# Row order of the expert gate and up weights, and the column step of the turned token rows

## The chip, the cores and the metric

The kernel runs on one core of one Trainium2 chip. The metric is the device time of one execution in microseconds (us), lower is better. A time shown is the median of several runs; a profile is one more execution, whose own time is given beside it.

## The reference

One layer of a hybrid model over 528 tokens (16 learned meta tokens and 512 real ones), width 1024, all float32: an mLSTM branch and a sparse attention branch, then a mixture of experts. The change touches the last part alone:

```python
scores = jax.nn.sigmoid((hf @ w_router).astype(jnp.float32))
...
_, idx = lax.top_k(jnp.where(in_group, sel_score, -jnp.inf), TOPK_EXPERTS)
...
for e in range(N_EXPERTS):
    he = jax.nn.silu(hf @ w_gate[e]) * (hf @ w_up[e])
    y = y + combine[:, e:e + 1] * (he @ w_down[e])
```

There are 16 experts, two of them chosen per token. `w_gate[e]` and `w_up[e]` are 1024 x 512, `w_down[e]` is 512 x 1024.

## The kernel before

The first 440 us of the span hold the layer norm, the projections, both branches and the output product. Then each token is routed, and for each expert a list of at most 128 token rows is made. An expert takes these steps:

- GpSimd gathers the rows of its list from DRAM into `xg` (128 rows on the partitions, 1024 columns, two buffers).
- TensorE turns them (`tokens`, L1548 to L1553): eight transposes of 128 columns each. In each of them the 128 columns of `xg` are the stationary operand, loaded by LDWEIGHTS, and the identity is the moving one. In the profile's names they read `wide<-ident,xg`: the moving operand stands first behind the arrow, the stationary one second.
- ScalarE and VectorE split the turned rows into a high and a low part in float32r (`xe_hi`, `xe_lo`).
- The weights come in six units of 1 MB per expert, 2048 float32 per partition: units 0 and 1 are the upper and lower 512 rows of `w_gate`, 2 and 3 those of `w_up`, 4 and 5 two column halves of `w_down`. SyncE issues one DMA per unit, in a fixed order, into 12 buffers `m_raw`; a buffer is filled again once VectorE has read it (the semaphore `m_lo_ready`). ScalarE rounds a unit into `m_hi`, VectorE makes `m_lo` from the rest, three buffers of each.
- TensorE multiplies (`m_unit`, L1537): four groups of contraction rows per unit, three matmuls of 512 columns each (high by high, high by low, low by high). The gate and up results go through `gate` and `hid`, are turned (`hidden`, L1559) and meet the down weights.
- ScalarE puts the result into `ye`, and GpSimd scatters its rows to DRAM.

The order on each engine is written out by hand. Expert 0's rows are turned ahead of its products, expert 1's behind them, and in the loop over experts 1 to 14 (`expert_pe`) the rows of the next expert are turned between the up and the down products. That makes 16 bursts of eight transposes (L1552). The last expert's result is kept on chip; the others are read back and added, and the closing layer norm follows. A second copy of the turning code (L1657) belongs to a branch that runs only when an expert has more than 128 tokens.

What the contraction order has to keep: row p of a weight group k must meet the turned column that lies on partition p. The order of rows inside the sum is otherwise free.

Of the kernel before, what the change touches and what calls it, by code (L numbers as in the profile page):

```python
# [19 lines left out]
P = 128  # L20
# [65 lines left out]
def build(nc, a, onehot, router_const, entries, no_token, slot_numbers, out, h_dram, table_row, negm_row, table_dram, h1_dram, list_dram, y_dram, zero_rows):  # L86
    w_in = a["w_in"][0].rearrange("(c p) n -> p c n", p=P)
    with ExitStack() as ctx:  # L88
        base = 16640

        def at(name, shape, dtype, kb):
            return nc.alloc_sbuf_tensor_at(name, shape, dtype, offset=base + int(kb * 1024))
# [10 lines left out]
        def little(name, shape, dtype=F32):  # L103
            nonlocal small_at
            n = int(np.prod(shape[1:])) * (2 if dtype in (BF16, F16) else 4)
            t = at(name, shape, dtype, small_at)
            small_at += -(-n // 32) * 32 / 1024
            assert small_at <= 62, small_at
            return t

        ident = little("ident", [P, P])
# [88 lines left out]
        rows = at("rows", [P, 3, T], F32, A0 + 128)  # L200
# [44 lines left out]
        xg = [at(f"xg{i}", [P, D], F32, x) for i, x in enumerate((24, 48))]  # L245
# [26 lines left out]
        wide = [ctx.enter_context(nc.psum_tensor(f"wide{i}", [P, 1024], F32)) for i in range(2)]  # L272
# [99 lines left out]
        def expert_unit(e, part):  # L372

            if part < 4:
                w = a["w_gate" if part < 2 else "w_up"][0]
                half = w[bass.ds(e, 1), (part % 2) * (D // 2):(part % 2 + 1) * (D // 2), :]
                return half.rearrange("o (k p) n -> p (o k) n", p=P)
            half = a["w_down"][0][bass.ds(e, 1), :, (part % 2) * (D // 2):(part % 2 + 1) * (D // 2)]
            return half.rearrange("o (k p) n -> p (o k) n", p=P)

        def is_last(n, j):

            return isinstance(j, int) and MR * j + n == MU * NE - 1
# [31 lines left out]
        def _(sp):  # L415
# [77 lines left out]
            def m_load(e, part, slot):  # L493
                sp.dma_start(m_raw[slot][:, :].rearrange("p (c n) -> p c n", c=4), expert_unit(e, part)).then_inc(m_loaded[slot], 16)
# [637 lines left out]
        def _(pe):  # L1132
            def take(b):

                pe.wait_ge(q["block_out"], max(b - 1, 1))
                return bank[b % 2]
# [31 lines left out]
            def by_token(outp, u, m, n, lo, hi):  # L1168

                wh, wl = has(u)  # L1170
                for k in range(KC):
                    mm = product(outp, (hT_hi[:, k, lo:hi], hT_lo[:, k, lo:hi]),
                                 (wh[:, k, m:m + n], wl[:, k, m:m + n]), k == 0, k == KC - 1)
                return mm

            pe.wait_ge(q["const_done"], 1)
            for i in range(TT):
                pe.wait_ge(q["xn_ready"], i + 1)
                for c in range(KC):
                    mm = nc.tensor.transpose(bank[c][:, i * P:(i + 1) * P], xn[:, i, c * P:(c + 1) * P], ident[:, :])  # L1180
# [4 lines left out]
            for c in range(KC):  # L1185
                mm = nc.tensor.transpose(bank[0][:, c * META:(c + 1) * META], xm[0:META, c * P:(c + 1) * P], ident[0:META, 0:META])
# [4 lines left out]
            def first_unit(pair, m, k, half):  # L1191

                lo = half * HALF
                return product(pair[:, 512 * half:512 * half + HALF], (wh0[:, k, m:m + P], wl0[:, k, m:m + P]),
                               (hT_hi[:, k, lo:lo + HALF], hT_lo[:, k, lo:lo + HALF]), k == 0, k == KC - 1)
# [5 lines left out]
            for k in range(2, KC):  # L1201
                pe.wait_ge(q["lo_x"], lo_turn(k))
                first_unit(low[0], 0, k, 0)
                mm = first_unit(low[0], 0, k, 1)
                if k == KC - 1:
                    mm.then_inc(q["block_done"], 1)
                for kk in range(4) if k == 3 else (k,) if k > 3 else ():
                    first_unit(low[1], R, kk, 0)
                    mm = first_unit(low[1], R, kk, 1)
# [26 lines left out]
            for i in range(TT):  # L1236
                mm = nc.tensor.transpose(bank[3][:, i * R:(i + 1) * R], cT[:, META + i * P:META + (i + 1) * P], ident[:, :])
# [6 lines left out]
            for i in range(TT):  # L1244
                mm = nc.tensor.transpose(bank[2][:, 448 + 8 * i:456 + 8 * i], smallT[64:72, META + i * P:META + (i + 1) * P], ident[64:72, 64:72])
# [34 lines left out]
            for n in range(2):  # L1280
                by_token(bank[3][:, 256 * n:256 * (n + 1)], 8 + n, 0, 256, 0, P)
                for t2 in range(2):
                    o = take(B_V + 2 * n + t2)
                    for t in range(2):
                        lo = META + (2 * t2 + t) * P
                        mm = by_token(o[:, t * 256:(t + 1) * 256], 8 + n, 0, 256, lo, lo + P)
# [10 lines left out]
            for i in range(TT):  # L1297
                mm = nc.tensor.transpose(bank[2][:, 340 + 4 * i:344 + 4 * i], rows[64:68, 0, META + i * P:META + (i + 1) * P], ident[64:68, 64:68])
# [6 lines left out]
            for h in range(MH):  # L1305
                mm = nc.tensor.matmul(bank[4][32 * h:32 * h + 32, :], kT[:, h, 0:32], qT[:, h, META:T], start=True, stop=True)
            mm.then_inc(q["st_done"], 1)
            for h in range(MH + 1):
                if h < MH:
                    if h:  # L1310
                        pe.wait_ge(q["w_ready"], h + 1)
                    for j in range(TT):
                        o = bank[5][:, :] if j == 0 else bank[6][:, 0:384] if j == 1 else bank[7][:, 0:256] if j == 2 else bank[7][:, 256:384]
                        mm = nc.tensor.matmul(o, kT[:, h, META + j * P:META + (j + 1) * P], qT[:, h, META + j * P:T], start=True, stop=True)
# [4 lines left out]
                if h:  # L1319
                    g = h - 1  # L1320
                    pe.wait_ge(q["w_ready"], h + 1)
                    for i in range(TT):
                        if i % 2 == 0:
                            o = take(B_NUM + 2 * g + i // 2)
                        oo = o[:, (i % 2) * (P + 1):(i % 2 + 1) * (P + 1)]
                        nc.tensor.matmul(oo, dw_meta[:, i * P:(i + 1) * P], v_ext[:, TT, g, :], start=True, stop=False)
                        for j in range(i + 1):
                            lo = DOFF[j] + (i - j) * P
                            mm = nc.tensor.matmul(oo, dw[:, g % 2, lo:lo + P], v_ext[:, j, g, :], start=False, stop=(j == i))
# [9 lines left out]
            for h in range(MH):  # L1339
                pe.wait_ge(q["hn_ready"], TT * (h + 1))  # L1340
                for i in range(TT):
                    mm = nc.tensor.transpose(bank[4 + h][:, i * P:(i + 1) * P], num[:, i, h, 0:P], ident[:, :])
# [57 lines left out]
            for n in range(2 * TT):  # L1400
# [23 lines left out]
                for pl in range(2):  # L1424
# [3 lines left out]
                    for j in range(qb + 1):  # L1428
                        for i in (2 * pl, 2 * pl + 1):
                            h = 4 * g + i  # L1430
                            mm = nc.tensor.matmul(place(i), v_h[:, j, h * AD:(h + 1) * AD], pT[:, j, i, :], start=False, stop=(j == qb))
# [9 lines left out]
            for half in range(2):  # L1441
                for br in range(2):
# [4 lines left out]
                    for i in range(4):  # L1447
# [4 lines left out]
                        o = bank[4 + i if br == 0 else i][:, :]  # L1452
                        for k in range(4):
                            mm = product(o, (wh[:, k, i * P:(i + 1) * P], wl[:, k, i * P:(i + 1) * P]),
                                         (xh[:, k, :], xl[:, k, :]), k == 0, k == 3)
# [77 lines left out]
            for j in range(TT):  # L1533
                mm = nc.tensor.matmul(bank[1][:, TT * NE:(TT + 1) * NE], ones_b[:, :], chosen[:, j, :], start=(j == 0), stop=(j == TT - 1))
# [13 lines left out]
            def tokens(slot, count):  # L1548

                pe.wait_ge(gathered[slot], count)  # L1550
                for c in range(KC):
                    mm = nc.tensor.transpose(wide[1][:, c * P:(c + 1) * P], xg[slot][:, c * P:(c + 1) * P], ident[:, :])  # L1552
                mm.then_inc(q["xe_done"], 1)  # L1553

            def hidden(e):
# [21 lines left out]
            for i in range(TT):  # L1577
                mm = nc.tensor.matmul(bank[3][:, 0:2], slots[0][:, i, :], facts[:, i, 0, :], start=(i == 0), stop=(i == TT - 1))
            mm.then_inc(q["router_done"], 1)
            pe.wait_ge(q["chosen_ready"], 3)  # L1580
            for e in range(2):
                for i in range(TT):
                    mm = nc.tensor.matmul(bank[2][:, 2 * e:2 * e + 2], slots[e][:, i, :], facts[:, i, e, :], start=(i == 0), stop=(i == TT - 1))
# [48 lines left out]
            for half in range(2):  # L1632
                for c in range(2):
                    mm = nc.tensor.transpose(bank[3 - half][:, c * P:(c + 1) * P], hid[:, (2 * half + c) * P:(2 * half + c + 1) * P], ident[:, :])
# [4 lines left out]
            for i in range(TT):  # L1639
                mm = nc.tensor.matmul(bank[7][:, 0:1], last_sel[:, i, :], e_weight[:, i:i + 1], start=(i == 0), stop=(i == TT - 1))  # L1640
# [4 lines left out]
            for k in range(4):  # L1645
                pe.wait_ge(q["hd_lo_ready"], NE + k // 2)
                mm = product(bank[4][:, :], (hd_hi[:, k, :], hd_lo[:, k, :]), (wh[:, k, :], wl[:, k, :]), k == 0, k == 3)
# [4 lines left out]
            with pe.If(over > P):  # L1652
                pe.wait_ge(q["yl_lo_ready"], 2)
                with pe.Fori(0, LISTS - NE) as w:
                    pe.wait_ge(q["o_gathered"], w * 16 + 16)
                    for c in range(KC):
                        mm = nc.tensor.transpose(wide[1][:, c * P:(c + 1) * P], xg[0][:, c * P:(c + 1) * P], ident[:, :])  # L1657
                    mm.then_inc(q["o_pe"], 1)
                    pe.wait_ge(q["o_act"], w * 4 + 1)
                    pe.sem_inc(q["passed"], 1)  # L1660
                    pe.wait_ge(q["o_loaded"], w * 96 + 96)
                    for part in range(4):
                        for k in range(4):
                            kk = k + 4 * (part % 2)
                            mm = nc.tensor.matmul(bank[part // 2][:, :], o_xe[:, kk, :], m_raw[part][:, k * 512:(k + 1) * 512], start=(kk == 0), stop=(kk == KC - 1))
                    mm.then_inc(q["o_pe"], 1)
                    pe.wait_ge(q["o_dve"], w + 1)
                    for c in range(F // P):
                        mm = nc.tensor.transpose(bank[3][:, c * P:(c + 1) * P], hid[:, c * P:(c + 1) * P], ident[:, :])
                    mm.then_inc(q["o_pe"], 1)  # L1670
                    pe.wait_ge(q["o_act"], w * 4 + 3)
                    for half in range(2):
                        for k in range(4):
                            mm = nc.tensor.matmul(bank[4 + half][:, :], o_hd[:, k, :], m_raw[4 + half][:, k * 512:(k + 1) * 512], start=(k == 0), stop=(k == 3))
                    mm.then_inc(q["o_pe"], 1)
                pe.wait_ge(q["o_act"], 4 * (LISTS - NE))
                pe.wait_ge(q["o_dve"], LISTS - NE + 4)
# [617 lines left out]
```

## Time and profile before

| | |
|---|---|
| median of 3 runs | 781.41 us (780.54 to 782.89) |
| profiled execution: its own time | 780.1 us |
| its span | 777.7 us |
| granted TensorE clock over the span | 0.981 of full speed |
| weights of the experts | 96 units of 1 MB |
| 1 MB weight DMAs, from issue to landing, median | gate 9.1, up 8.5, down 9.8 us |

The span is the time from the first to the last instruction. It is 2.4 us shorter than the execution's own time. Busy times are sums of an engine's instruction durations. A matmul of 512 columns is shown with a duration of 0.39 us, but the next one starts 0.23 us later, since they are pipelined; so distances between starts, not durations, say what TensorE costs.

### The profile page before, as it was taken

What the parts mean: (1) busy time and instruction counts of PE and PEld (TensorE: products, weight loads), DVE (VectorE), ACT (ScalarE), POOL (GpSimd) and SP (SyncE); (2) the same over time, 40 slices, a digit from 0 to 9 for tenths busy, and PEclk for the clock granted to TensorE, in tenths of its full rate; (3) what the DMA queues carried; (4) which work ended last, traced back from release to release, by engine and by line L of the source; (5) the groups of instructions that cost most, each with busy time, mean ns of one, the idle gap of its engine ahead of it and who ended that gap; (6) DMA issues with size and microseconds to landing.
All of it is one profiled execution on the core that took longest, in us unless ns stands there. A gap on an engine that the chain in (4) does not pass through costs nothing. (4 is left out here: it accounts for less than half of the span.)

```text
span 777.7 us, 10958 instructions
## 1 busy us (share of the span) xinstructions
PE 733.2 (94%) x4039; PEld 599.0 (77%) x4039; DVE 595.8 (77%) x830; ACT 428.8 (55%) x511; POOL 80.4 (10%) x120
## 2 busy tenths in 40 slices
PE   3899999999999999999999678999999999999995
PEld 3877999987777777878888556888888888888872
DVE  6977999796764445523766789899989889989988
ACT  5643343345555445742220515878777887888755
POOL 6010000000110000000001111111111211122002
PEclk9999999999999999999999969999999999999998
DMA  9665223420462111342279946999999999999163
GB/s 263 171 218 182 94 61 103 163 70 1 149 248 95 56 55 55 109 163 93 70 199 405 316 158 228 349 382 398 399 400 387 409 395 400 396 402 391 49 238 152
DMA packets 105106, 172.46 MB, mean 222 GB/s; under 512 B 20944, under 2 KB 41744, under 8 KB 104876
## 3 DMA queue, kind: packets, MB, share of 16 engines
q1 hardware_dynamic: 94928, 152.84, 55.3%
q0 software_dynamic: 4608, 12.92, 4.2%
q10 hardware_dynamic: 5532, 6.20, 2.5%
q8 instruction: 24, 0.39, 0.2%
q14 instruction: 14, 0.11, 0.0%
HBM read 161.58 MB, written 21.10 MB: 235 GB/s over the span
## 5 line engine op out<-in xcount | busy, mean ns | idle before, releaser
L2012 DVE TENSOR_TENSOR m_lo<-m_raw,m_hi 128x2048 fp32r<-128x2048 f32 x95 | 214.9, 2289 | 28.4 <-ACT m_hi L1005 27.9
L1005 ACT ACTIVATE m_hi<-m_raw 128x2048 fp32r<-128x2048 f32 x95 | 179.0, 1917 | 22.3 <-PE low L1148 21.8
L1146 PE MATMUL low<-m_hi,xe_hi 128*128 128x512 f32 x256 | 103.4, 404 | 1.1 <-DVE xe_lo L2088 0.6
L1148 PE MATMUL low<-m_hi,xe_lo 128*128 128x512 f32 x256 | 100.4, 392 | 0.0
L1147 PE MATMUL low<-m_lo,xe_hi 128*128 128x512 f32 x256 | 100.3, 392 | 0.0
L1146 PE MATMUL low<-hT_hi,w_hi 128*128 128x512 f32 (+1 forms) x240 | 94.4, 393 | 3.1 <-DVE hT_lo L1743 1.8
L1707 DVE TENSOR_TENSOR w_lo<-raw,w_hi 128x2048 fp32r<-128x2048 f32 x28 | 64.3, 2295 | 38.3 <-ACT w_hi L732 38.2
L1147 PE MATMUL low<-hT_lo,w_hi 128*128 128x512 f32 (+1 forms) x240 | 92.1, 384 | 0.0
L1148 PE MATMUL low<-hT_hi,w_lo 128*128 128x512 f32 (+1 forms) x240 | 91.5, 381 | 0.0
L732 ACT ACTIVATE w_hi<-raw 128x2048 fp32r<-128x2048 f32 x28 | 53.5, 1910 | 16.5 <-PE wide L1148 8.3
L1146 PEld LDWEIGHTS low<-m_hi,xe_hi 128*128 128x128 f32 x256 | 48.4, 189 | 14.3 <-DVE m_lo L2012 3.1
L1148 PEld LDWEIGHTS low<-m_hi,xe_lo 128*128 128x128 f32 x256 | 48.4, 189 | 10.5
L1147 PEld LDWEIGHTS low<-m_lo,xe_hi 128*128 128x128 f32 x256 | 48.6, 190 | 9.2
L1146 PEld LDWEIGHTS low<-hT_hi,w_hi 128*128 128x128 f32 x240 | 45.8, 191 | 12.7 <-issue 2.3
L1148 PEld LDWEIGHTS low<-hT_hi,w_lo 128*128 128x128 f32 x240 | 45.8, 191 | 8.9
L1147 PEld LDWEIGHTS low<-hT_lo,w_hi 128*128 128x128 f32 x240 | 45.8, 191 | 8.3 <-issue 0.2
L1146 PE MATMUL wide<-m_hi,hd_hi 128*128 128x512 f32 x128 | 51.2, 400 | 0.0
L1148 PE MATMUL wide<-m_hi,hd_lo 128*128 128x512 f32 x128 | 50.0, 391 | 0.0
L1147 PE MATMUL wide<-m_lo,hd_hi 128*128 128x512 f32 x128 | 49.9, 390 | 0.0
L1146 PE MATMUL wide<-hT_hi,w_hi 128*128 128x264 f32 x128 | 36.9, 288 | 1.1 <-ACT relu L813 1.0
L1147 PE MATMUL wide<-hT_lo,w_hi 128*128 128x264 f32 x128 | 36.3, 283 | 0.0
L1148 PE MATMUL wide<-hT_hi,w_lo 128*128 128x264 f32 x128 | 36.2, 283 | 0.0
(412 smaller groups left out, 1401.6 us busy)
## 6 DMA issues: line engine op xcount, KB each, us to landing
m_raw<-in_w_gate SPq DMA_DIRECT2D x32, 1024.0 KB, 9.1
m_raw<-in_w_up SPq DMA_DIRECT2D x32, 1024.0 KB, 8.5
m_raw<-in_w_down SPq DMA_DIRECT2D x31, 1024.0 KB, 9.8
raw<-in_w_in SPq DMA_DIRECT2D x19, 1024.0 KB, 6.0
raw<-in_w_out SPq DMA_DIRECT2D x4, 1024.0 KB, 5.0
y<-y_dram SPq DMA_DIRECT2D x8, 512.0 KB, 6.4
table_dram<-table_row ACTq DMA_DIRECT2D x1, 2624.0 KB
strips<-table_dram SPq DMA_DIRECT2D x8, 264.0 KB, 4.2
```

Of the source, the lines that this page charges most:

```text
L732: nc.scalar.activation(w_hi[:, u % SPL, :], raw[:, u % RAW, :], ACT.Copy).then_inc(q["hi_ready"], 1)
L1005: nc.scalar.activation(m_hi[n % MS][:, :], (m_spare if is_last(n, j) else m_raw[slot])[:, :], ACT.Copy).then_inc(q["m_hi_ready"], 1)
L1146: nc.tensor.matmul(outp, lh, rh, start=first, stop=False)
L1147: nc.tensor.matmul(outp, lh, rl, start=False, stop=False)
L1148: return nc.tensor.matmul(outp, ll, rh, start=False, stop=last)
L1707: v.tensor_tensor(w_lo[:, u % SPL, :], raw[:, u % RAW, :], w_hi[:, u % SPL, :].bitcast(F32), ALU.subtract).then_inc(q["lo_ready"], 1)
L2012: v.tensor_tensor(m_lo[n % MS][:, :], (m_spare if is_last(n, j) else m_raw[n % MR])[:, :], m_hi[n % MS][:, :].bitcast(F32), ALU.subtract). ...
```

## The change

The DMA that fetches a gate or up unit takes the 512 weight rows in another order. Before, partition p received rows p, 128+p, 256+p and 384+p: four pieces of 2 KB. Now it receives rows 4p to 4p+3, which lie together: 8 KB. The down units stay as they were. So that the same rows meet, the turned columns are picked to match: transpose c of a burst took columns 128c to 128c+127 of `xg`, and now takes column 512(c//4) + 4x + c%4 for x from 0 to 127, which is a step of four float32, or 16 bytes. Number, kind and order of all instructions are the same on every engine.

```diff
@@ expert_unit
-                return half.rearrange("o (k p) n -> p (o k) n", p=P)
+                return half.rearrange("o (p k) n -> p (o k) n", p=P)
             half = a["w_down"][0][bass.ds(e, 1), :, (part % 2) * (D // 2):(part % 2 + 1) * (D // 2)]
             return half.rearrange("o (k p) n -> p (o k) n", p=P)
+
+        def row_chunk(rows, c):
+
+            return rows[:, :].rearrange("s (h x k) -> s h k x", h=2, k=4)[:, c // 4, c % 4, :]
@@ tokens
-                    mm = nc.tensor.transpose(wide[1][:, c * P:(c + 1) * P], xg[slot][:, c * P:(c + 1) * P], ident[:, :])
+                    mm = nc.tensor.transpose(wide[1][:, c * P:(c + 1) * P], row_chunk(xg[slot], c), ident[:, :])
@@ the branch for an expert with more than 128 tokens
-                        mm = nc.tensor.transpose(wide[1][:, c * P:(c + 1) * P], xg[0][:, c * P:(c + 1) * P], ident[:, :])
+                        mm = nc.tensor.transpose(wide[1][:, c * P:(c + 1) * P], row_chunk(xg[0], c), ident[:, :])
```

## Rows read from the trace of the kernel before

**Rows 1.** Windows: busy us per engine, TensorE clock, DMA share, GB/s.

```profile
440.00:480.00 40.00, 28.63 (x185) 21.06 (x185) 35.13 (x88) 12.78 (x13) 4.89 (x3) 0.74 0.55 188
...
560.00:600.00 40.00, 40.00 (x189) 32.96 (x188) 35.84 (x20) 32.16 (x23) 6.28 (x8) 1.00 1.04 395
```

**Rows 2.** Waits between 480 and 720 us: total, times, longest.

```profile
ACT m_hi L1005 <- PE low L1148: 16.4, 27, 0.8
...
PEld low L1146 <- DVE m_lo L2012: 3.1, 13, 0.2
```

**Rows 3.** Waits of SyncE's DMA queue, 380 to 740 us.

```profile
SPq L494 <- DVE m_lo L2012: 229.7, 83, 22.6
```

**Rows 4.** The tile m_raw, 480 to 720 us.

```profile
L1005 ACT ACTIVATE m_hi<-m_raw x81: 1902/1918/1928, 481.2 to 717.3; 128x2048 fp32r<-128x2048 f32 x81
...
DMA to landing us min/median/max: 5.1/9.1/10.9
```

**Rows 5.** DMA queues, 560 to 640 us: packets, MB, share of 16 engines.

```profile
q1 hardware_dynamic: 14322, 28.44, 93.7%
q0 software_dynamic: 1296, 3.34, 10.5%
```

**Rows 6.** Timeline of TensorE around two bursts of the loop.

```profile
564.93 0.39 PE L1148 MATMUL low<-m_hi,xe_lo 128*128 128x512 f32 x1
...
565.17 1.03 PE L1552 MATMUL wide<-ident,xg 128*128 128x128 f32 x8
...
565.96 0.48 PE L1146 MATMUL wide<-m_hi,hd_hi 128*128 128x512 f32 x1
...
582.97 1.03 PE L1552 MATMUL wide<-ident,xg 128*128 128x128 f32 x8
```

**Rows 7.** Line L1552, all 128 transposes: duration in ns, min/median/max.

```profile
L1552 PEld LDWEIGHTS wide<-ident,xg x128: 138/140/230, 459.1 to 726.0; 128*128 128x128 f32 x128
L1552 PE MATMUL wide<-ident,xg x128: 270/272/421, 459.5 to 726.1; 128*128 128x128 f32 x128
```

**Rows 8.** Timeline near the end: weight loads for a matmul of one column.

```profile
750.46 0.97 PEld L1640 LDWEIGHTS wide<-e_weight,last_sel 128*128 128x128 f32 x8
```

**Rows 9.** VectorE reductions: one with a step of 128 bytes, two contiguous.

```profile
L2030 DVE TENSOR_REDUCE wsum<-low x1: 423/423/423, 417.1 to 417.1; 128x32 f32<-128x256 f32 x1
...
443.31 0.25 DVE L2064 TENSOR_REDUCE grp<-pairs 128x16 f32<-128x96 f32 x1
443.60 0.17 DVE L2068 TENSOR_REDUCE tmp_r<-grp 128x4 f32<-128x16 f32 x1
```

**Rows 10.** Timelines of the first two bursts, with ScalarE and VectorE behind the second.

```profile
459.52 1.84 PE L1552 MATMUL wide<-ident,xg 128*128 128x128 f32 x8
461.08 1.68 PE L1592 MATMUL low<-m_hi 128*128 128x512 f32 x6
...
480.29 1.02 ACT L1046 ACTIVATE xe_hi<-wide 128x1024 fp32r<-128x1024 f32 x1 [5.21 <-PE wide L1552]
...
482.95 0.49 PE L1146 MATMUL low<-m_hi,xe_hi 128*128 128x512 f32 x1 [0.56 <-DVE xe_lo L2088]
```

**Rows 11.** Gathers and scatters: issue in the loop, and landing between 560 and 640 us.

```profile
567.72 0.98 POOL L641 DMA_INDIRECT xg<-h_dram,now_source  x1 [0.79 <-POOL now_source L638]
574.53 1.01 POOL L648 DMA_INDIRECT y_dram<-ye,now_result  x1 [0.89 <-POOL now_result L645]
...
DMA to landing us min/median/max: 6.7/7.0/7.3
...
DMA to landing us min/median/max: 6.5/6.6/6.6
```

**Rows 12.** Timeline of ScalarE: first split of expert weights, and GpSimd's first gather.

```profile
442.14 1.90 ACT L1005 ACTIVATE m_hi<-m_raw 128x2048 fp32r<-128x2048 f32 x1
...
451.87 1.21 POOL L655 DMA_INDIRECT xg<-h_dram,source_row  x1 [13.19 <-DVE source_row L2130]
```

## The prediction

> **What bounds the kernel now.** I read the windows first. From 480 to 720 us, where the experts run, every window looks like the one of [rows 1]: TensorE is busy for all of its 40 us at the full clock, and the DMA engines' share is 1.04. So two resources look full at once, and the question is which of them sets the pace. The timeline of TensorE gives the period: a burst of transposes starts at 565.17 and the next at 582.97, so an expert takes 17.80 us [rows 6]. It can be built up from TensorE alone. The 72 matmuls of 512 columns start 0.2265 us apart, which makes 16.31 us; twelve transposes (eight of L1552, four of L1559) at 0.108 us make 1.30 us; a pause for `m_lo` is the rest. The pauses are 3.1 us in 13 times over 240 us, 0.24 us an expert [rows 2]. Together 17.85 us. TensorE is the bound.
>
> The DMAs follow it. In the list of waits ScalarE's splitting of a weight unit waits for TensorE's matmuls (16.4 us in all), and no row there has it waiting for a load [rows 2]. SyncE in turn waits for `m_lo`, that is for free buffers, for 229.7 us [rows 3]. A unit lands 9.1 us after its issue at the median and 10.9 us at the most [rows 4]. A buffer's turn is 12 units, two experts or 35.6 us, so about 24 us are left between landing and use. The traffic, though, is close to full: 28.44 MB of weights and 3.34 MB of gathers and scatters in 80 us take 93.7 and 10.5 % of the engines [rows 5].
>
> In the routing stage from 440 to 480 us TensorE is busy for 28.63 us of 40 and the DMA share is 0.55 [rows 1]. It waits there for VectorE's lists and for the first gather. The first weight split starts at 442.14 with no wait in front, and the first gather at 451.87 when its list is ready [rows 12]; neither waits for a weight load.
>
> **The change, part by part: the loads.** 64 units, gate and up of 16 experts, arrive in pieces of 8 KB instead of 2 KB. The bytes are the same. The packet time now: 93.7 % of 16 engines for 80 us is 1199 us of engine time for 28.44 MB, 23.7 GB/s each. With fewer pieces that rate can rise by an amount that no row shows. Bounds: nothing, or that the weights' share falls in proportion to a fixed cost per piece. Either way the time gained is hidden behind 24 us of slack per unit, since TensorE's pace asks for the loads. I cost it at nothing. Should that cover be gone, because larger pieces slow the loads, it takes a sustained loss of rate: demand is 397 GB/s on average in that stage, and the share is at its top, so each per cent of slower weight traffic would cost 0.18 us an expert once the 24 us are used up; over 15 experts they absorb 24/267 or 9 %. I put no cost here.
>
> **The gathers.** They share the engines with the 8 KB pieces and could land later. A gather is issued at 567.72 and its rows are turned two bursts later, at 600.8, so 33 us for a landing of 7.0 us. A scatter is issued at 574.53 and lands 6.6 us later, and GpSimd's next work comes with the burst at 582.97 [rows 6, 11]. Both can double without a cost. Nothing.
>
> **The transposes.** This is the part on the critical path. A burst has eight starts in 1.03 us, and the last lasts 0.272 us, so the gap is (1.03 − 0.272)/7 = 0.108 us [rows 6, 7]. What sets this gap? Eight loads of the same size for a matmul of one column take 0.97 us, of which the last is 0.19: (0.97 − 0.19)/7 = 0.111 us [rows 8]. With next to nothing to multiply the gap is the same, so the weight load sets it: 128 columns in 0.108 us, 0.84 ns a column. The new step falls exactly on it: one column per 16 bytes instead of four. No row shows a weight load with a step, so I bound its cost from both sides. A gain is excluded, since the same columns have to be read.
>
> Lower bound, nothing: the nearest row with a step is VectorE's reduction of 256 elements at a step of 128 bytes, in 0.423 us. Contiguous reductions take 0.17 us for 16 elements and 0.25 us for 96, that is 1.0 ns an element, so 256 contiguous ones would take 0.17 + 0.24 = 0.41 us [rows 9]. Here the step costs nothing at 1.0 ns an element (from PSUM, on another engine). Upper bound: the contiguous matmuls read 16 bytes, four columns, in 4/512 of 0.2265 us, 1.77 ns [rows 6]. If 16 bytes cannot be had faster than that, a load of 128 columns takes 0.226 us and the gap doubles.
>
> In between I choose nothing. A weight load asks for a column each 0.84 ns, close to the 1.0 ns at which the step was free; and 1.77 ns is only what the matmul asks for, not shown to be a limit. It is the weaker of the two arguments by no wide margin.
>
> The Trainium skill speaks against the change (SBUF — State Buffer, section "Door 1: The DMA port swizzle"): SBUF has lines of 16 bytes, at least two hits per line are needed for full bandwidth, and each access to a new line pays a penalty. A step of four float32 has one hit per line. The page gives no size, so by it the sum would be that of the first rival below; no weight load of this trace has a step, so the trace neither agrees nor differs.
>
> **The sum.** 780.1 us of the profiled execution (span 777.7 and 2.4 around it) + 0 for loads + 0 for gathers + 0 for transposes = 780.1. The median of the runs lies 1.3 us above the profiled execution, so 781.4 us as it would be timed.
>
> **Rivals.** *The step doubles the gap* (slower, chance 0.24). The first load of a burst, 0.226 us, still fits under the matmul before it (0.24 us from 564.93 to 565.17); the seven gaps grow by 0.226 − 0.108 = 0.118, 0.83 us a burst. Fourteen bursts in the loop have TensorE working on both sides, and all of it is carried: 11.6 us. The burst at 459.52 runs at the lower clock (a gap of (1.84 − 0.42)/7 = 0.20 us) with TensorE's own work behind it: about 1.5 us. Behind the second burst TensorE waits for `xe_lo` until 482.95, and of its 0.83 us some 0.5 arrive there, since ScalarE starts at 480.29 [rows 10]. Sum 13.6 us, time 795.0. For it: the upper bound. Against it: VectorE's free step. It decides from 0.02 us a gap on: about 112 gaps times 0.02 is 2.3 us, 0.3 %.
>
> *A part of it* (slower, 0.07): gap 0.14 to 0.18, 4 to 8 us, 785 to 790. *More than double* (slower, 0.04): each column costs what four do now, so a gap of 0.43 us; then the first load no longer hides either, (7 × 0.32 + 0.2) × 15 is 37 us, time about 820.
>
> *Large pieces starve the gathers or the last loads* (slower, 0.03). It decides once a scatter lands more than 8.4 us after its issue (574.53 to 582.97), and costs that excess per expert; a landing of 10 us would give 15 × 1.6 = 24 us, 805.
>
> *Lighter DMA traffic helps elsewhere* (faster, 0.07). The places would be the routing stage and the end, where transfers are on the path. No weight load is waited for there, so I see 0 to 1 us, and only an unseen contention between loads and engines could give 3 us, 778.
>
> That the change doesn't do what it says, so that the 8 KB are cut into 2 KB pieces again, alters nothing in the sum; only the packet counts would tell.
>
> **How the numbers follow.** About 0.3 %, 2.3 us, is what a measurement of this kernel can tell from no change. No cost at all has a chance of 0.55, time 781.4. Faster: 0.07. Slower: 0.24 + 0.07 + 0.04 + 0.03 = 0.38. The likeliest case alone has the range 780 to 783. The range given reaches from 779.6 to 796.5: below it lies most of the faster case (0.06), above it the large losses (0.07) and a little of the doubling.
>
> **What the profile after would show.** The bursts of L1552 in the loop: still 1.03 us, or 1.8 for the doubling, with LDWEIGHTS of 138 to 140 ns or some 250. The period between bursts: 17.80 us, or 18.6. Gate and up packets: 64 units times 512 now; at 8 KB the main queue would have about 24,600 fewer of its 94,928, and its share of the engines would fall below 93.7 % in the window of 560 to 640. ScalarE's splits should still wait for TensorE alone. The prediction is wrong if the gap of the transposes grows, or if a wait for a load or a scatter turns up in the loop.

## The result, and the profile after

The changed kernel takes 783.34 us (median of 20 runs, 781.83 to 784.85); beside it the kernel before takes 781.69 us (20 runs, 780.3 to 784.74). The ratio is 1.0018 with a 95 % interval of 1.001 to 1.0027: slower by 0.18 %, which is 1.4 us (the two medians lie 1.65 us apart), clear of noise and inside the 0.3 % that the prediction counted as no change.

The loads did what was asked. This is the page of the changed kernel (the queue's packets, MB and share of 16 engines, over the whole span), and under it the tile m_raw and the queues in the windows of [rows 4, 5]:

```profile
q1 hardware_dynamic: 70352, 152.84, 54.0%
...
m_raw<-in_w_gate SPq DMA_DIRECT2D x32, 1024.0 KB, 7.2
```

```profile
DMA to landing us min/median/max: 5.0/7.5/9.0
```

```profile
q1 hardware_dynamic: 6942, 28.17, 90.7%
q0 software_dynamic: 1296, 3.34, 10.5%
```

The main queue has 24,576 packets fewer than its 94,928 of before, the number for pieces of 8 KB (64 units of 128 packets instead of 512). A unit lands after 7.5 us instead of 9.1, and the packets take 90.7 % of the engines instead of 93.7 for nearly the same traffic (28.17 and 28.44 MB). Not all of the 1.6 us is owed to the pieces: in the run below that keeps the old loads and has the step alone, a unit lands after 8.3 us. All of this is faster, and the kernel is slower.

The waits between 480 and 720 us show the same picture as [rows 2]: ScalarE's splits wait for TensorE and for no load, and TensorE's pauses are as before.

```profile
ACT m_hi L1009 <- PE low L1152: 16.5, 27, 0.8
...
PEld low L1150 <- DVE m_lo L2016: 2.9, 12, 0.3
```

So TensorE still sets the pace. Its timeline, to be read against [rows 6] (the changed code stands four lines lower, L1552 is now L1556):

```profile
585.42 0.39 PE L1152 MATMUL low<-m_hi,xe_lo 128*128 128x512 f32 x1
585.65 1.12 PE L1556 MATMUL wide<-ident,xg 128*128 128x128 f32 x8
586.53 0.48 PE L1150 MATMUL wide<-m_hi,hd_hi 128*128 128x512 f32 x1
```

A burst lasts 1.12 us instead of 1.03, and the matmul behind it starts 0.88 us after the burst's start instead of 0.79 (0.86 to 0.88 in other bursts of the loop). The line's own view gives the weight loads (duration in ns, min/median/max), for [rows 7]:

```profile
L1556 PEld LDWEIGHTS wide<-ident,xg x128: 196/209/230, 461.0 to 729.7; 128*128 128x128 f32 x128
L1556 PE MATMUL wide<-ident,xg x128: 270/283/421, 461.4 to 729.9; 128*128 128x128 f32 x128
```

The recorded duration of a load with the step has gone from 140 to 209 ns, but the gap between two transposes only from 0.108 to (1.12 − 0.284)/7 = 0.119 us: loads overlap the matmul before them, and a duration is not a pace. In the loop the bursts run from 496.01 to 729.03 us in 13 periods, 17.92 us each; before, from 493.98 to 725.37, it was 17.80.

The span itself is 781.8 us against 777.7. Of these 4.1 us, 1.9 have already arisen at the first burst (461.39 against 459.52). They aren't the change's: compared instruction by instruction, TensorE is 1.8 us late from 39 us of the span on, and the first load of an expert's weights is issued at 402.0 us. So the whole spans don't measure the change; the medians and the periods do.

### The profile page after: what moved, and what is told of

The parts are those of the page before. It is cut to its first block and busy times, and to the rows that moved or that the text cites. A ratio compares the mean times of both kernels' runs of the same rounds, so it can differ in the third digit from the quotient of the medians.

```text
span 781.8 us, 10958 instructions
## 1 busy us (share of the span) xinstructions
PE 734.9 (94%) x4039; PEld 601.0 (77%) x4039; DVE 596.0 (76%) x830; ACT 429.3 (55%) x511; POOL 77.1 (10%) x120
```

## The experiments

**One half alone: the loads.**

```diff
-                return half.rearrange("o (k p) n -> p (o k) n", p=P)
+                return half.rearrange("o (p k) n -> p (o k) n", p=P)
```

> The 8 KB loads alone; the transposes keep their contiguous columns, so rows of weights meet the wrong columns and the output is not the reference's. Theory A (the step of the transposes costs it all): time as before within 0.1 per cent, period between two bursts of the loop 17.80 us. Theory B (the larger pieces disturb TensorE or the scatters): +0.1 to +0.2 per cent, period about 17.9 us, scatters landing in some 8.3 us instead of 6.6.

Measured: 781.92 us beside 781.78, ratio 1.0005 (0.9996 to 1.0013). No difference that the times can tell; the interval alone would leave room for theory B's 0.1 %, and the period decides. It is the old one, 17.80 us over the 13 periods of the loop; two neighbouring bursts of its timeline lie 17.81 us apart and last 1.03 us:

```profile
567.17 1.03 PE L1552 MATMUL wide<-ident,xg 128*128 128x128 f32 x8
584.98 1.03 PE L1552 MATMUL wide<-ident,xg 128*128 128x128 f32 x8
```

The loads land after 7.5 us, as in the changed kernel. The scatters do get slower, as theory B supposed. This is the landing of the tile ye between 560 and 640 us, 6.5/6.6/6.6 before [rows 11]:

```profile
DMA to landing us min/median/max: 8.0/8.2/8.4
```

They carry no cost all the same: the period has not moved. So the scatters beside the larger pieces take longer, and the loads are shorter, and nothing waits for either.

**The other half alone: the step.**

```diff
-                    mm = nc.tensor.transpose(wide[1][:, c * P:(c + 1) * P], xg[slot][:, c * P:(c + 1) * P], ident[:, :])
+                    mm = nc.tensor.transpose(wide[1][:, c * P:(c + 1) * P], xg[slot][:, :].rearrange("s (h x k) -> s h k x", h=2, k=4)[:, c // 4, c % 4, :], ident[:, :])
```

> The step of four columns alone; weights in the old order, so the output is not the reference's. Theory A: the whole loss, +0.18 per cent (1.4 us), gap of the transposes 0.119 us instead of 0.108, period 17.9 us. Theory B: the burst is 0.08 us longer and nothing else, period 17.88 us at the most and the time +0.05 to +0.15 per cent.

Measured: 783.32 us, ratio 1.0020 (1.0009 to 1.0031), the whole of the loss. In its trace the loop's bursts run from 494.5 to 727.3 us, 13 periods of 17.91 us. The bursts:

```profile
566.14 1.12 PE L1552 MATMUL wide<-ident,xg 128*128 128x128 f32 x8
...
601.94 1.12 PE L1552 MATMUL wide<-ident,xg 128*128 128x128 f32 x8
```

The extra period of 0.11 us times 14 bursts is 1.5 us, 0.2 %: theory A, and period and median agree. Theory B isn't excluded by the time, whose interval reaches into its 0.05 to 0.15 %, but by the period, which is 0.03 us over what it allowed. The burst itself explains 0.08 of the 0.11: it has seven gaps, each 0.011 us longer. The starts of all 13 periods show the other 0.03 us spread over the matmuls between the bursts, some nanoseconds at a time; no wait in the list grew by it.

**A longer step.** The same edit with `h=1, k=8`, 32 bytes from column to column.

> A step of eight columns, 32 bytes, with the old weights (output not the reference's). Theory A1 (one new 16-byte line per column is the cost, however far): the same gap as with four, 0.119 us, and the same time. Theory A2 (the cost grows with the distance): a gap above 0.13 us and +0.4 per cent or more.

Measured: 782.68 us, ratio 1.0011 (1.0002 to 1.0019). The cost doesn't grow with the distance, so A2 falls. A1 falls too: it is smaller than with four. The times don't show that, their intervals overlap, but the burst and the period do. A burst lasts 1.05 us, a gap of (1.05 − 0.274)/7 = 0.111 us and not 0.119, and the period is 17.84 us and not 17.91. The line's view in the loop has loads of 192 ns and matmuls of 274, not 209 and 283:

```profile
L1552 PEld LDWEIGHTS wide<-ident,xg x112: 185/192/196, 496.9 to 729.7; 128*128 128x128 f32 x112
L1552 PE MATMUL wide<-ident,xg x112: 270/274/277, 497.1 to 729.8; 128*128 128x128 f32 x112
```

```profile
568.49 1.05 PE L1552 MATMUL wide<-ident,xg 128*128 128x128 f32 x8
```

**The disputed cost by itself.** Ahead of the second burst, extra work on rows that are there anyway; for each step a line of its own (shown: the first and the last group, both with step 1):

```diff
+            pe.wait_ge(gathered[1], 16)
+            for c in range(32):
+                nc.tensor.transpose(wide[1][:, c % 8 * P:(c % 8 + 1) * P], xg[1][:, c % 8 * P:(c % 8 + 1) * P], ident[:, :])
...
+            for c in range(16):
+                nc.tensor.matmul(bank[6 + c % 2][:, 0:256], ident[:, :], xg[1][:, 0:256], start=True, stop=True)
```

> The kernel before with extra work ahead of expert 1's burst: 32 transposes each with steps of 1, 2, 4, 8 and again 1 column from the same buffer, then 16 matmuls of 256 columns each whose moving operand has steps of 1, 2, 4 and again 1. Weight loads of TensorE: at steps 1 and 2 140 ns and a gap of 0.108 us, at 4 and 8 some 210 ns and 0.12 us if a new line per column is the cost; 2 would lie in between if every skipped byte counted. Moving operand: no change at step 2; at step 4 the gap stays (fp32 is fed slowly enough) or doubles if a line takes more than a column's time.

The timeline of TensorE, transposes with steps of 1, 2, 4, 8 and 1 (L1600 to L1608) and matmuls whose moving operand has steps of 1, 2, 4 and 1 (L1610 to L1616; a float32 matmul shows as two instructions). It is one execution, of 835.4 us, and only the spacing in it is used; the granted clock is 1.00 throughout:

```profile
479.62 3.66 PE L1600 MATMUL wide<-ident,xg 128*128 128x128 f32 x32
483.12 4.00 PE L1602 MATMUL wide<-ident,xg 128*128 128x128 f32 x32
486.95 4.04 PE L1604 MATMUL wide<-ident,xg 128*128 128x128 f32 x32
490.83 3.74 PE L1606 MATMUL wide<-ident,xg 128*128 128x128 f32 x32
494.40 3.66 PE L1608 MATMUL wide<-ident,xg 128*128 128x128 f32 x32
497.90 7.07 PE L1610 MATMUL wide<-xg,ident 128*128 128x256 f32 x32
504.81 7.41 PE L1612 MATMUL wide<-xg,ident 128*128 128x256 f32 x32
512.06 14.60 PE L1614 MATMUL wide<-xg,ident 128*128 128x256 f32 x32
526.48 7.09 PE L1616 MATMUL wide<-xg,ident 128*128 128x256 f32 x32
```

With the last instruction's duration taken off and 31 gaps, the transposes stand 0.1093 us apart at step 1, 0.1199 at 2, 0.1212 at 4, 0.1118 at 8 and 0.1093 again at 1. The moving operand is another matter: 0.216, 0.227 and 0.451 us for 256 columns at steps 1, 2 and 4. The same step of four that costs a weight load a tenth doubles a matmul's time. And step 2, with two columns to each 16 bytes, costs the weight load nearly as much as step 4, while step 8, with a new 16 bytes for each column, costs it a fifth of that: a new line per column is not what it pays for. Both guesses of the expectation for the weight load fail, and its doubling of the moving operand at step 4 came true.

The probe also corrects a reading of the prediction. At step 1, 256 moving columns take 0.216 us, so the 128 columns of the identity alone take 0.108 us. The prediction let the weight load alone set the gap of a burst; the moving side asks for the same time, so the two are level and a slower load isn't hidden behind it.

**Four times over.** Each burst is done four times in a row, with contiguous columns and, in the changed kernel, with the step:

```diff
-                for c in range(KC):
+                for c in [c % KC for c in range(4 * KC)]:
```

> The kernel before with every burst of eight transposes done four times over, columns contiguous: 24 more gaps of 0.109 us in each of 16 bursts. If TensorE carries all of them: 14 bursts of the loop give 14 x 2.62 = 36.7 us, the two before the loop some 5 us at the low clock and 1 to 2 us, so 823 to 826 us. Together with the next one it magnifies the cost of the step by four.

> The changed kernel with every burst done four times over. Theory A (each gap of the loop costs 0.0119 us more with the step, as the first probe showed, 0.1212 against 0.1093): 14 x 31 x 0.0119 = 5.2 us over the run with contiguous columns, and up to 0.5 us from the burst behind expert 0's products. Theory B (a fixed cost per burst or a chance difference): 1.4 us over it, as with one burst.

Measured: 826.15 us contiguous (ratio to the kernel before 1.0561, 1.0546 to 1.0577) and 829.35 us with the step (1.0598, 1.058 to 1.0616). The bursts in the two timelines, contiguous first:

```profile
561.33 3.65 PE L1552 MATMUL wide<-ident,xg 128*128 128x128 f32 x32
581.79 3.65 PE L1552 MATMUL wide<-ident,xg 128*128 128x128 f32 x32
```

```profile
561.87 3.99 PE L1556 MATMUL wide<-ident,xg 128*128 128x128 f32 x32
582.65 4.02 PE L1556 MATMUL wide<-ident,xg 128*128 128x128 f32 x32
603.49 3.99 PE L1556 MATMUL wide<-ident,xg 128*128 128x128 f32 x32
```

The period is 20.46 us with contiguous columns; with the step it is 20.78 and 20.84 in turn, 20.81 on the mean. So the step costs 0.35 us an expert where it cost 0.11 to 0.12 with one burst: it goes with the number of transposes, and 31 gaps, each 0.011 us longer, make 0.34. (This run has the 8 KB loads too, which cost nothing by themselves.) Over 14 bursts that is 4.9 us in the traces, near theory A's 5.2; the medians differ by 3.2 us, more than theory B's 1.4. The two ratios' intervals leave room from 0.2 to 5.5 us, so the times alone don't decide, and the timelines do. The contiguous run also shows the other half of the argument, that a burst on TensorE is carried in full: 24 more gaps of 0.109 make 2.62 us, and the period grew by 20.46 − 17.80 = 2.66. The time, 826.15 us, lies at the upper end of the 823 to 826 expected.

**More steps.** A second probe of the same kind, again one execution (840.75 us) of which only the spacing is used; its granted clock is 1.00 too.

> 24 transposes each of one column set at steps 1, 2 (from column 0 and 1), 3, 4 (from 0 and 3), 5, 6, 7, 8 (from 0 and 5), then 12 matmuls of 128 columns each with a moving operand at steps 1, 2, 3, 4, 5, 8. Theory A (steps that revisit the same few positions of a longer line cost): even steps 2, 4, 6 at 0.12 us, odd ones near 0.11, 8 at 0.112. Theory B (any step costs the same 0.01 us): all of 2 to 7 at 0.12. Moving operand: a jump only once each column needs a new 16-byte line, so 1 to 3 near 0.11 us and 4, 5 and 8 near 0.22.

The timeline, in the order of the expectation (L1600 to L1620 transposes, L1622 to L1632 matmuls of 128 columns, two instructions each); here L1602 and L1604 are step 2 from columns 0 and 1, L1608 and L1610 step 4 from 0 and 3:

```profile
481.37 2.78 PE L1600 MATMUL wide<-ident,xg 128*128 128x128 f32 x24
483.99 3.04 PE L1602 MATMUL wide<-ident,xg 128*128 128x128 f32 x24
...
489.75 2.92 PE L1606 MATMUL wide<-ident,xg 128*128 128x128 f32 x24
492.50 3.04 PE L1608 MATMUL wide<-ident,xg 128*128 128x128 f32 x24
...
498.26 3.04 PE L1612 MATMUL wide<-ident,xg 128*128 128x128 f32 x24
501.14 3.43 PE L1614 MATMUL wide<-ident,xg 128*128 128x128 f32 x24
504.40 3.12 PE L1616 MATMUL wide<-ident,xg 128*128 128x128 f32 x24
507.36 2.85 PE L1618 MATMUL wide<-ident,xg 128*128 128x128 f32 x24
...
512.73 2.84 PE L1622 MATMUL wide<-xg,ident 128*128 128x128 f32 x24
515.41 2.89 PE L1624 MATMUL wide<-xg,ident 128*128 128x128 f32 x24
518.13 4.32 PE L1626 MATMUL wide<-xg,ident 128*128 128x128 f32 x24
522.28 5.61 PE L1628 MATMUL wide<-xg,ident 128*128 128x128 f32 x24
527.71 5.70 PE L1630 MATMUL wide<-xg,ident 128*128 128x128 f32 x24
533.23 5.78 PE L1632 MATMUL wide<-xg,ident 128*128 128x128 f32 x24
```

From one group's start to the next and over 24 transposes, the contiguous group takes 2.62 us, steps 2, 4 and 5 take 2.88, step 3 2.75, step 6 3.26, step 7 2.96, step 8 2.69. Neither theory holds: odd steps cost too, and the sizes differ, from 3 % at step 8 to 24 % at step 6. The column at which the pattern starts makes no difference (L1602 and L1604 take 2.88 us each). What rule orders these numbers stays open. For the moving operand the rule is clear and is in the last section; its expectation missed step 3, put near 0.11 us and measured at 0.173.

**Where 8 KB pieces could have paid.** To take TensorE off the path, the third matmul of each weight group is left out (the turned rows' low part by the weights' high part, which makes the product less exact), once with the old loads and once with the new ones:

```diff
-                    mm = product(outp, (x_hi[:, kk, :], x_lo[:, kk, :]), (wh[:, k, :], wl[:, k, :]),
-                                 k == 0 and part != 1, k == 3 and part != 0)
+                    nc.tensor.matmul(outp, x_hi[:, kk, :], wh[:, k, :], start=(k == 0 and part != 1), stop=False)
+                    mm = nc.tensor.matmul(outp, x_hi[:, kk, :], wl[:, k, :], start=False, stop=(k == 3 and part != 0))
```

> The kernel before without the third matmul of each group (turned rows' low part by the weights' high part), so the product is less exact and TensorE has a third less to do in the expert units: 48 matmuls, about 12.4 us an expert. VectorE's 15.7 us and the DMA engines' 17 us become the bounds. Theory A (the old loads are then the bound): period about 17.3 us, ScalarE's splits wait for m_raw loads, landing well over 9.1 us, time 770 to 776. Theory B (VectorE or the chain between engines is the bound, not the loads): period 16 to 17 us, no wait for loads, 760 to 770.

> The same with the gate and up weights in 8 KB pieces and contiguous transposes (output not the reference's). Theory A: the loads are the bound and their packets' share falls by 3 per cent, so the period falls by some 0.4 us an expert, 4 to 7 us in all under the run with 2 KB pieces. Theory B: no difference.

Measured: 763.03 us (ratio to the kernel before 0.9763, 0.9743 to 0.9782) and 762.81 us (0.9744, 0.9724 to 0.9763). No difference that the intervals allow to tell, and the 13 periods of the loop average 16.46 and 16.45 us: theory B. Theory A was right in one point, that the loads land later (a median of 14.5 us with the old ones, 13.2 with the new), but ScalarE waited for a load once, for 0.2 us, with the old ones, and never with the new. The window from 520 to 560 us (busy us of TensorE, its weight loads, VectorE, ScalarE and GpSimd, then clock, DMA share and GB/s), old loads first, and the row of TensorE's wait:

```profile
520.00:560.00 40.00, 35.35 (x160) 26.88 (x161) 40.00 (x25) 35.26 (x26) 36.65 (x9) 1.00 1.05 409
...
PEld low L1544 <- DVE m_lo L2012: 52.5, 49, 4.8
```

```profile
520.00:560.00 40.00, 34.94 (x159) 26.26 (x158) 40.00 (x24) 35.26 (x26) 37.54 (x8) 1.00 1.03 422
```

VectorE is busy for all 40 us in both, and TensorE waits for its `m_lo`: the next bound behind TensorE is VectorE, and the loads come only after it. At the usual period of 15.54 us they still keep up. The new loads do raise what the DMA engines move in this window, to 422 GB/s at a lower share, but even with TensorE out of the way this buys nothing.

GpSimd is busy nearly all the time as well: for 36.65 and 37.54 of the 40 us, where it was busy for 6.28 in the kernel before [rows 1]. Its copy of one row number took 0.48 us there; here some take 8.6 us, and in both runs two of the 13 periods last 21.5 to 21.7 us. In each of these two ScalarE waits 3.7 us for GpSimd before it writes `ye`, and in the run with the old loads TensorE stands still for 4.35 us soon after. From that run:

```profile
564.94 8.57 POOL L638 COPY now_source<-source_row 128x1 int32 x1
...
580.42 1.03 ACT L1060 ACTIVATE ye<-wide 128x1024 f32<-128x1024 f32 x1 [3.66 <-POOLq L682]
```

So the average period is 16.46 us and not 15.54. Why GpSimd's copies take longer here was not tested. A kernel that is bound by its loads was not tried.

## Why the prediction was wrong

**What bounds the kernel** stood as written. TensorE has no idle time worth naming in the loop, and the test of it is the burst four times as long: 2.62 us of added gaps lengthened the period by 2.66. (The 17.85 us built up beside the 17.80 read were both worked out from the kernel before and test nothing new.)

**The loads at nothing** were right, and so was their cover. They land earlier (7.5 us, not 9.1; 8.3 in the run with the step alone), nobody waited for them, and the loads alone give a ratio of 1.0005 with 1 inside the interval. The rate per engine rose from the 23.7 GB/s that the prediction worked out to 28.17 MB / (0.907 × 16 × 80 us) = 24.3 GB/s.

**The gathers and scatters at nothing** were right, on less margin than "both can double" said. Scatters went from 6.6 to 8.3 us, and the slowest reached the point given for that rival, 8.4 us. The run with the loads alone has the same landings and the old period. So the rival was right that scatters would land later; whether more than 8.4 us would cost anything was not tested.

**The transposes at nothing** is the step that failed: the term of the sum that was put at 0 measured 1.5 us. The choice was between nothing, after VectorE's reduction, and a doubled gap, after the reading rate of the contiguous matmuls. Both rows stood for other machinery, one for VectorE reading PSUM and one for the moving operand. The first probe gives 0.0119 us a gap: a tenth of the gap, nearer to the chosen end but not it. In the loop the seven longer gaps make 0.08 us an expert, the period of the run with the step alone grew by 0.11, 1.5 us in all, and that run measured 0.20 % (0.09 to 0.31). The prediction named the growth of this gap as its own sign of being wrong. Its threshold, 0.02 us a gap for 0.3 %, held: 0.012 stays under it. The forecast of 781.4 us was for no change at all, and the measured loss is real, if under the bound of 0.3 %. That 783.34 us lies in the range given says little, since that range was widened for the doubling; it lies just above the 780 to 783 of the likeliest case.

**The rivals.** The doubling is refuted for the stationary side; had the stepped columns been the moving operand, the probe's doubled time would have applied. "A part of it" was the right mechanism with a size too large (0.14 to 0.18 us a gap and 4 to 8 us; it is 0.12 and 1.5). Lighter traffic gave no gain that the times can tell.

**The rule of the Trainium skill** that the prediction weighed (SBUF — State Buffer, section "Door 1: The DMA port swizzle": at least two hits per 16-byte line for full bandwidth) pointed to the right sign. As a rule for the weight load it doesn't fit: step 2 has two hits per line and costs 0.0106 us a gap, step 4 has one and costs 0.0119, step 8 has one and costs 0.0025. For the moving operand the trace agrees with it: step 2 is nearly free (0.227 against 0.216 us) and step 4 takes twice the time.

**What stays open**: the rest of the period, and why step 6 is the worst and step 8 nearly free. The changed kernel's period is 0.12 us longer where seven gaps explain 0.08. With a step of eight it is 0.04 longer where they explain 0.02, and with four times the transposes 0.35 longer where they explain 0.34. So a rest of 0.01 to 0.04 us comes with every step and doesn't grow with the number of transposes.

## What to carry to other kernels

Cheaper loads are worth nothing while the list of waits shows no engine waiting for one: here the median landing of a load fell from 9.1 to 7.5 us with 8 KB pieces, and that gained nothing, and what they asked for in return landed on the engine that sets the pace. When a layout has to be paid for with a step of float32 columns, put the step on the operand that is loaded as weights, not on the one that streams: at four columns a tenth against a doubling, though at six the weight side paid 24 % too. And for an edit on the critical path, "no cost" from a row of another engine is a bound and not a value: a probe of a few dozen instructions gives the value.

## What the runs showed of the hardware

The moving operand of a float32 matmul is paid per line of 16 bytes, once the lines are what limits it. For 128 float32 columns the second probe's starts, group to group over 24 instructions, are 2.68 us at step 1 (0.112 us each), 2.72 at step 2, 4.15 at step 3 (0.173) and 5.43 at step 4 (0.226), 5.52 at step 5 (0.230). Steps 3 and 4 touch 96 and 128 lines, which is 1.80 and 1.77 ns a line. The first probe has the same price at step 2: 256 columns on 128 lines in 0.227 us, 1.77 ns a line, just over the 0.216 us that the columns take at step 1. Beyond step 4, where the number of lines no longer grows, the time hardly does: the length of 24 at step 8 is 5.78 us against 5.61 at step 4. That these are lines of 16 bytes is read from where the curve bends; no run varied the alignment of the moving operand. The price is that of the prediction's upper bound, worked out from contiguous float32r matmuls; whether those are held by their lines too no run shows.

The stationary operand is not paid that way: 128 lines in 0.121 us is 0.95 ns a line, half of what the moving side needs.

At the lower clock a step of four is not seen at all. The first burst of the kernel before and that of the run with the step alone both took 1.84 us, that of the changed kernel 1.91, the granted clock of the stretch from 450 to 459 us being 0.50 in all three. The starts lie 0.212 us apart in each (1.91 and 1.84 differ in the recorded end of the last transpose alone), and the weight loads were 230 ns at most [rows 7, 10]. In the run with the new loads alone the first burst came at the full clock, in 1.03 us, and so it did in both probes, whose program up to there is that of the kernel before. So which clock that burst gets differs between executions. It shifts what follows: in the run with the new loads alone the second burst starts 21.98 us behind the first, in the kernel before 19.70.
